# Two transfers of a weight stream cut into 120 and 8 rows, in a one-layer encoder kernel on eight cores

## The chip, the cores and the metric

The kernel runs on one Trainium2 chip, on 8 of its cores, as one program with other data on each. The metric is device time in microseconds of the slowest core. Each core has TensorE (PE), VectorE (DVE), ScalarE (ACT), GpSimd (POOL) and the queue of SyncE (SP), and 16 DMA engines that move data from HBM to the on-chip memory.

## What is computed

One layer of an encoder over 256 tokens of width 2048, all in float32:

```python
h = layer_norm(x, ln_in_g, ln_in_b)
y = hybrid_mixer(h, w_in[l], q_norm_g[l], w_uq[l], kv_norm_g[l], w_ukv[l], ...)
h = layer_norm(DEEPNORM_ALPHA * h + y, ln_mix_g[l], ln_mix_b[l])
y = peer_ffn(h, w_peer_q[l], peer_sub_keys[l], peer_u[l], peer_v[l])
h = layer_norm(DEEPNORM_ALPHA * h + y, ln_ffn_g[l], ln_ffn_b[l])
```

The mixer projects `h` with `w_in`, runs a diagonal state space model and latent attention side by side, and joins them:

```python
merged = jax.nn.sigmoid(g_attn) * (attn @ w_proj_attn) + jax.nn.sigmoid(g_ssm) * (ssm @ w_proj_ssm)
return merged @ w_out
```

The feed-forward part picks 16 experts for each token and each of 8 heads by product keys, and takes one row of `u_tab` and one of `v_tab` per expert:

```python
u = u_tab[et]
act = jax.nn.gelu(jnp.einsum('td,tkd->tk', xt, u))
return jnp.einsum('tk,tkd->td', gt * act, v_tab[et])
```

## The kernel before

Each core makes the output of 32 tokens. It reads all the weights itself, so that no core waits for another. The weights are cut into 123 units (`UNITS`): 122 of 128 rows by 2048 floats (1 MB, 8 KB in each row), and `kr`, half as large. A unit has a name of stage, block and part, such as ("proj_a", 0, 6). The stages that matter here are `proj_a` (the attention's output projection, parts 0 to 15), `out` (`w_out`, parts 0 to 15, right behind) and `peer` (the expert query).

The order of all work is written out in a string, `PLAN`, and every engine walks through the same list `STEPS`. A unit lies in one of 8 slots of 8 KB per partition named `ring`; between some time after the state space carries and the second peer block there are 6 more, named `extra`. The function `homes` gives each unit the slot that has been unused for longest; slot numbers 0 to 7 are `ring`, 8 to 13 `extra`. SP issues one DMA per unit, in the order of use (L432). Before each it waits, with the semaphore `s_used` that PE counts up, until PE has used the unit that held the slot before. PE waits for a unit with `landed(u)`: the slot's own semaphore `s_land` has to reach 16 times the number of units that have come to that slot so far (`NTH_AT`). A DMA adds 16 to its semaphore when all of it has landed. Unit ("proj_a", 0, 6) goes to slot 11, the fourth of `extra`, and ("out", 0, 6) to slot 13, the last of them.

When the stream ends, the same slots take the expert rows: 64 gathers of 128 rows of 8 KB, issued by POOL (L685), 32 from the table `u` and 32 from `v`. DVE multiplies each `u` gather with `h_rep` (L1059), PE each `v` gather with the weights `wd` (L1406). A layer norm of 32 tokens ends the kernel (L869 to L882), and SP writes the output.

Of the kernel before, what the change touches and what calls it, by code (L numbers as in the profile page):

```python
# [32 lines left out]
P = 128  # L33
# [94 lines left out]
NUNIT = len(UNITS)  # L128
UNIT = {x: n for n, x in enumerate(UNITS)}
# [44 lines left out]
def homes():  # L174

    last, slots, before = [None] * SLOTS, [], []
    for u in range(NUNIT):
        fresh = [n for n in range(SLOTS) if last[n] is None and (n < RING or MORE_FROM <= u < MORE_UNTIL)]
        used = sorted((last[n], n) for n in range(RING if not MORE_FROM <= u < MORE_UNTIL else SLOTS)
                      if last[n] is not None)  # L180
        n = fresh[0] if fresh else used[0][1]
        slots.append(n)
        before.append(last[n])
        last[n] = u
    order = sorted(range(RING, SLOTS)) + sorted(range(RING), key=lambda n: last[n])
    return slots, before, order, last


HOME, UNIT_BEFORE, GATHER_HOME, LAST_UNIT = homes()
NTH_AT = [HOME[:u + 1].count(HOME[u]) for u in range(NUNIT)]  # L190

EARLY = {"ident": P, "fours": P, "twos": ROPE, "valid": TT, "ln_in": 2 * KC, "dskip": SC, "quarter": 4}
LATE = {"turn": T, "rope_own": ROPE}
# [8 lines left out]
def build(nc, a, out):  # L202
    with ExitStack() as ctx:
        def sem(name):
            return ctx.enter_context(nc.semaphore(name))

        def at(name, kib, shape, dt=F32, more=0):
            return nc.alloc_sbuf_tensor_at(name, shape, dt, offset=BASE + int(kib * 1024) + more)
# [19 lines left out]
        u = at("u", 128, [P, TT, SSM])  # L228
# [94 lines left out]
        s_land = [sem(f"unit_landed{i}") for i in range(SLOTS)]  # L323
# [63 lines left out]
        def unit_slot(u):  # L387
            return slots[HOME[u]]

        def landed(u):  # L390
            return s_land[HOME[u]], 16 * NTH_AT[u]

        def slot(g):
            return slots[GATHER_HOME[g % SLOTS]]
# [16 lines left out]
        @block.sync  # L411
        def _(sp):
            sp.dma_start(prm[:, 0:3, :], a["ssm_prm"]).then_inc(s_par, 16)
            for t in range(TT):
                sp.dma_start(x[:, t, :], a["x"][t]).then_inc(s_x[t], 16)
            sp.dma_start(early[:], a["early"]).then_inc(s_const, 16)
            sp.dma_start(ring[0][:], a["stream"][0]).then_inc(s_land[0], 16)
            sp.dma_start(bc_in[:], a["ssm_bc"]).then_inc(s_bc, 16)
            n = 0
            for u, (stage, b, p) in enumerate(UNITS):  # L420
                if UNIT_BEFORE[u] is not None:
                    sp.wait_ge(s_used, UNIT_BEFORE[u] + 1)
                elif HOME[u] == SLOTS - 1:
                    sp.wait_ge(s_bu, EIGHTS)
                elif HOME[u] >= RING:
                    sp.wait_ge(s_carry, SC)
                if u == 0:
                    n += 1
                elif stage == "kr":
                    sp.dma_start(unit_slot(u)[:, 0:KC * ROPE], a["kr"]).then_inc(s_land[HOME[u]], 16)  # L430
                else:
                    sp.dma_start(unit_slot(u)[:], a["stream"][n]).then_inc(s_land[HOME[u]], 16)  # L432
                    n += 1
            sp.wait_ge(s_rows, 2)
            sp.dma_start(out, res[:]).then_inc(s_outd, 16)
            sp.wait_ge(s_outd, 16)
# [632 lines left out]
        def _(pe):  # L1069
# [39 lines left out]
            for st in STEPS:  # L1109
                kind, *rest = st  # L1110
                if kind == "unit":
                    stage, b, p = rest
                    w = unit_slot(u_count)
                    if stage in ROWS:
# [3 lines left out]
                        if b == 0 and (stage, p) in needs:  # L1118
                            pe.wait_ge(*needs[stage, p])
                        pe.wait_ge(*landed(u_count))  # L1120
                        for j in range(4):
                            o = acc_now[TO * j:TO * (j + 1), :]
# [13 lines left out]
                    elif stage == "ssm":  # L1136
# [3 lines left out]
                        elif p == 0:  # L1140
                            pe.wait_ge(s_turned, SC)
                        pe.wait_ge(*landed(u_count))
                        for t in range(TT):
                            for j in range(4):
# [4 lines left out]
                    elif stage == "kv":  # L1149
                        if p == 0:  # L1150
                            pe.wait_ge(s_cread, 4)
                        pe.wait_ge(*landed(u_count))
                        for t in range(TT):
                            for j in range(4):
                                last = pe.matmul(kvb[t][:], hT[:, 4 * p + j, t * P:(t + 1) * P],  # L1155
                                                 w[:, 512 * j:512 * (j + 1)], start=p == 0 and j == 0,
                                                 stop=p == 3 and j == 3)
                        last.then_inc(s_used, 1)
                    else:
                        o = next_small((stage, b, p))  # L1160
                        pe.wait_ge(*landed(u_count))

                        for k in range(KC):
                            r = slice(ROPE * (k % 2), ROPE * (k % 2) + ROPE)
                            last = pe.matmul(o[r, 0:T], w[:, ROPE * k:ROPE * (k + 1)], hT[:, k, :], start=k < 2,
                                             stop=k >= KC - 2)
                        last.then_inc(s_small, 1)
                        pe.wait_ge(*made((stage, b, p)))
                        pe.sem_inc(s_used, 1)
# [366 lines left out]
```

## Time and profile before

| | us |
|---|---|
| median of 3 runs | 611.74 |
| lowest, highest | 611.58, 613.38 |
| the profiled execution | 613.71 |
| its span, slowest core (5) | 611.8 |
| its other cores | 607.0 to 611.0 |

The profile follows one execution. The span goes from the first to the last instruction of the slowest core; the execution's own time of 613.71 us has about 1.9 us around it. Of the span PE is busy for 65%, DVE 36%, POOL 33%, ACT 13%. A table of windows lists busy time of each engine in a stretch, and at its end three numbers: the granted clock of TensorE, the DMA share, and GB/s. The DMA share is the mean busy share of the core's 16 DMA engines: 1.00 is all 16 at work, 1/16 is 0.06. A packet is counted in the window in which it starts, so a short window can stand slightly above 1.

### The profile page before, as it was taken

The numbers are of one execution on the slowest core, as the hardware profiler recorded it, in microseconds if no ns is written. First come the engines' busy times: TensorE is split into PE (matmuls) and PEld (weight loads), VectorE is DVE, ScalarE is ACT, GpSimd is POOL, SyncE is SP. The second block draws the span as 40 slices with busy tenths as digits, with TensorE's granted clock in tenths as the row PEclk, the third lists the DMA queues.
The fourth block names the chain that finished last, engine by engine and source line by source line (L and its number), as shares of the span: only waits on it lengthen the run. The fifth ranks groups of instructions, "written<-read, shape, count | busy, mean of one in ns | idle before, by whom it ended". The sixth has DMA issues, their size and how long they took to land.

```text
span 611.8 us, 5638 instructions; the slowest of 8 cores (607.0 to 611.8 us)
## 1 busy us (share of the span) xinstructions
PE 394.6 (65%) x2152; PEld 153.2 (25%) x2152; DVE 218.5 (36%) x564; ACT 79.7 (13%) x152; POOL 203.8 (33%) x240
## 2 busy tenths in 40 slices
PE   0899979999899979786675558553016205403654
PEld 0534334356453335362110013222000000000000
DVE  6830100038795010100000031779995371273002
ACT  3601112100311243210010012011000000000000
POOL 0299898600055110000000000313554484475310
PEclk9988889899798989898865657775555555555565
DMA  8999999999999999999999999999999999999992
GB/s 237 341 341 313 334 338 342 341 344 322 338 344 339 339 348 322 336 339 349 344 343 325 341 343 346 346 337 315 338 336 333 342 335 336 343 336 337 335 334 84
DMA packets 28172, 200.89 MB, mean 328 GB/s; under 512 B 3273, under 2 KB 3529, under 8 KB 3826
## 3 DMA queue, kind: packets, MB, share of 16 engines
q1 hardware_dynamic: 18576, 132.10, 63.9%
q0 software_dynamic: 9216, 67.11, 32.5%
q10 hardware_dynamic: 354, 1.32, 0.6%
q8 instruction: 17, 0.28, 0.2%
q14 instruction: 9, 0.07, 0.0%
HBM read 200.26 MB, written 0.26 MB: 328 GB/s over the span
## 4 chain that ended last, share of the span: by engine, by line
PE 40%; DMA 22%; DVE 13%; POOL 11%; issue 11%; ACT 3%; SPq 0%; DVEq 0%; POOLq 0%; ACTq 0%
DMA extra<-in_stream 10%; PE bank L1145 10%; PE bank L1133 10%; POOL ring L685 7%; PE bank L1155 5%; POOL extra L685 4%; DVE junk L1059 4%; DMA ring<-in_stream 3%; DMA extra<-in_experts_v,idx 3%; DMA ring<-in_experts_v,idx 2%; PE bank L1235 2%; DMA x<-in_x 2%; PE bank L1320 1%; PE bank L1127 1%; PE bank L1304 1%
## 5 line engine op out<-in xcount | busy, mean ns | idle before, releaser
L685 POOL DMA_INDIRECT extra<-in_experts_u,idx x18 | 28.3, 1574 | 199.9 <-DVEq L1048 174.8
L1406 PE MATMUL bank<-ring,wd 128*32 128x512 f32 x160 | 38.7, 1061 | 48.5 <-DMA ring<-in_experts_v,idx 48.5
L1406 PE MATMUL bank<-extra,wd 128*32 128x512 f32 x96 | 22.0, 1006 | 67.3 <-DMA extra<-in_experts_v,idx 67.3
L1145 PE MATMUL bank<-ring,hT 128*128 128x512 f32 x128 | 62.9, 651 | 1.7 <-DMA ring<-in_stream 1.7
L1133 PE MATMUL bank<-ring,hT 128*32 128x512 f32 x376 | 56.5, 701 | 4.8 <-DMA ring<-in_stream 4.3
L1059 DVE SCALAR_TENSOR_TENSOR junk<-ring,h_rep 128x2048 f32<-128x2048 f32 x14 | 32.1, 2293 | 43.0 <-DMA ring<-in_experts_u,idx 41.9
L1059 DVE SCALAR_TENSOR_TENSOR junk<-extra,h_rep 128x2048 f32<-128x2048 f32 x18 | 41.2, 2292 | 9.1 <-DMA extra<-in_experts_u,idx 8.4
L685 POOL DMA_INDIRECT ring<-in_experts_v,idx x20 | 35.4, 1771 | 22.4 <-issue 18.7
L1145 PEld LDWEIGHTS bank<-ring,hT 128*128 128x128 f32 x128 | 25.7, 205 | 36.3 <-issue 35.4
L806 DVE TENSOR_TENSOR ssm_m<-bank,bb_rows 128x512 f32<-128x512 f32 x16 | 10.3, 684 | 64.1 <-PE bank L1235 63.9
L685 POOL DMA_INDIRECT ring<-in_experts_u,idx x14 | 16.7, 1192 | 30.5 <-issue 30.5
L666 POOL TENSOR_TENSOR xs<-z_own,turns 128x512 f32<-128x512 f32 x4 | 5.1, 1270 | 61.0 <-DVE z_own L863 61.0
L1406 PEld LDWEIGHTS bank<-ring,wd 128*32 128x32 f32 x160 | 4.0, 140 | 83.1 <-DMA ring<-in_experts_v,idx 54.6
L1133 PE MATMUL bank<-ring,mixT 128*32 128x512 f32 x72 | 16.5, 1006 | 12.0 <-DMA ring<-in_stream 11.3
L1406 PEld LDWEIGHTS bank<-extra,wd 128*32 128x32 f32 x96 | 2.5, 137 | 86.8 <-issue 61.1
L685 POOL DMA_INDIRECT extra<-in_experts_v,idx x12 | 16.8, 1396 | 22.3 <-issue 18.9
L1133 PEld LDWEIGHTS bank<-ring,hT 128*32 128x32 f32 x376 | 11.8, 120 | 27.9 <-issue 21.8
L618 POOL TENSOR_TENSOR tab_m<-powers,lam_pw 128x16 f32<-128x16 f32 (+6 forms) x14 | 10.2, 729 | 24.6 <-DVEq L746 23.5
L958 DVE SCALAR_TENSOR_TENSOR res<-res,bank 128x512 f32<-128x512 f32 x1 | 0.7, 689 | 48.9 <-PE bank L1133 48.9
L603 ACT ACTIVATE wgt<-dot 128x8 f32<-128x8 f32 x4 | 0.8, 208 | 132.5 <-DVE junk L1059 132.5
L869 DVE BATCH_NORM_STATS2 stats<-bank 128x6 f32<-128x512 f32 x1 | 0.7, 700 | 48.3 <-PE bank L1406 48.3
L1104 PE MATMUL bank<-early,x 128*128 128x128 f32 x32 | 5.7, 357 | 18.1 <-ACT x L463 18.1
(302 smaller groups left out, 635.8 us busy)
## 6 DMA issues: line engine op xcount, KB each, us to landing
ring<-in_stream SPq DMA_DIRECT2D x93, 1024.0 KB, 22.3
extra<-in_stream SPq DMA_DIRECT2D x29, 1024.0 KB, 30.2
x<-in_x SPq DMA_DIRECT2D x2, 1024.0 KB, 8.8
bc_in<-in_ssm_bc SPq DMA_DIRECT2D x1, 1024.0 KB, 15.3
keysT<-in_keysT ACTq DMA_DIRECT2D x1, 1024.0 KB, 11.2
ring<-in_kr SPq DMA_DIRECT2D x1, 512.0 KB
ring<-in_experts_v,idx POOLq DMA_INDIRECT x20, 14.9
extra<-in_experts_u,idx POOLq DMA_INDIRECT x18, 15.2
```

The costliest lines, as they stand in the source:

```text
L618: pool.tensor_tensor(m0, c, pc, ALU.mult)
L685: pool.indirect_dma_start(out=slot(g)[:], out_offset=None, in_=a["experts_" + w], in_offset=at_).then_inc(s_gath[g % SLOTS], 16)
L806: last = dve.tensor_tensor(m[c], v, b, ALU.mult)
L1059: dve.scalar_tensor_tensor(junk[:], slot(g)[:], 1.0, h_rep[:], ALU.mult, ALU.mult, accum_out=dot[:, b, i // 4, i % 4:i % 4 + 1]).then_inc( ...
L1127: last = pe.matmul(o[:, v], olT[:, p, TO * h:TO * (h + 1)], w[:, 512 * j + P * n:512 * j + P * (n + 1)], start=p == n == 0, stop=p == part ...
L1133: last = pe.matmul(o, source[stage](k), w[:, 512 * j:512 * (j + 1)], start=p == 0, stop=p == parts - 1)
L1145: last = pe.matmul(o[t][:], hT[:, 4 * p + j, t * P:(t + 1) * P], w[:, 512 * j:512 * (j + 1)], start=p == 0 and j == 0, stop=p == 3 and j == 3)
L1155: last = pe.matmul(kvb[t][:], hT[:, 4 * p + j, t * P:(t + 1) * P], w[:, 512 * j:512 * (j + 1)], start=p == 0 and j == 0, stop=p == 3 and j ...
L1235: last = pe.matmul(o[:, 64 * n:64 * (n + 1)].rearrange("p (a h) -> p a h", a=TT), powers[:, s, n % 2, :], u[:, :, 32 * s:32 * (s + 1)], st ...
L1304: pe.matmul(o, qaT[:, c, w], ckvT[:, c, :], start=c == 0, stop=False)
L1320: last = pe.matmul(o[:], ckv[:, t, c * P:(c + 1) * P], probsT[:, t, :], start=t == 0, stop=t == TT - 1)
L1406: last = pe.matmul(acc[0][TO * c:TO * (c + 1), :], wd[b % 2][:, i, :], slot(g)[:, 512 * c:512 * (c + 1)], start=False, stop=n == PAIRS * P ...
```

## The change

Two units are loaded by two DMAs each, one for rows 0 to 119 and one for rows 120 to 127. Both add 16 to the slot's semaphore, so the number of DMAs that have come to a slot is counted by a function, `landings`, in place of the list `NTH_AT`.

```diff
@@ -187,7 +187,15 @@
 HOME, UNIT_BEFORE, GATHER_HOME, LAST_UNIT = homes()
-NTH_AT = [HOME[:u + 1].count(HOME[u]) for u in range(NUNIT)]
+
+
+IN_TWO = {UNIT["proj_a", 0, 6], UNIT["out", 0, 6]}
+FIRST_ROWS = 120
+
+
+def landings(u):
+
+    return sum(2 if n in IN_TWO else 1 for n in range(u + 1) if HOME[n] == HOME[u])
...
@@ -388,7 +396,7 @@
         def landed(u):
-            return s_land[HOME[u]], 16 * NTH_AT[u]
+            return s_land[HOME[u]], 16 * landings(u)
...
@@ -428,6 +436,10 @@
                     n += 1
                 elif stage == "kr":
                     sp.dma_start(unit_slot(u)[:, 0:KC * ROPE], a["kr"]).then_inc(s_land[HOME[u]], 16)
+                elif u in IN_TWO:
+                    for r in (slice(0, FIRST_ROWS), slice(FIRST_ROWS, P)):
+                        sp.dma_start(unit_slot(u)[r, :], a["stream"][n][r, :]).then_inc(s_land[HOME[u]], 16)
+                    n += 1
                 else:
                     sp.dma_start(unit_slot(u)[:], a["stream"][n]).then_inc(s_land[HOME[u]], 16)
```

On SP's queue, around ("proj_a", 0, 6), there stood before (`extra_72` to `extra_77` are the six slots of `extra`, `ring_51` is a slot of `ring`; each row is one issue):

```order
L432 DMA extra_74<-in_stream 128x2048
L432 DMA extra_75<-in_stream 128x2048
L432 DMA extra_76<-in_stream 128x2048
L432 DMA extra_77<-in_stream 128x2048
L432 DMA ring_51<-in_stream 128x2048
```

and now:

```order
L444 DMA extra_74<-in_stream 128x2048
L441 DMA extra_75<-in_stream 120x2048
L441 DMA extra_75<-in_stream 8x2048
L444 DMA extra_76<-in_stream 128x2048
L444 DMA extra_77<-in_stream 128x2048
```

The issue for the fourth slot has become two that follow each other; all later ones stand one place further back. On the same queue, 14 units later, around ("out", 0, 6), there stood before:

```order
L432 DMA extra_75<-in_stream 128x2048
L432 DMA extra_76<-in_stream 128x2048
L432 DMA extra_77<-in_stream 128x2048
L432 DMA ring_51<-in_stream 128x2048
L432 DMA ring_52<-in_stream 128x2048
```

and now, with the waits of each row behind it (`unit_used` is `s_used`):

```order
L444 DMA extra_75<-in_stream 128x2048 [waits unit_used]
L444 DMA extra_76<-in_stream 128x2048 [waits unit_used]
L441 DMA extra_77<-in_stream 120x2048 [waits unit_used]
L441 DMA extra_77<-in_stream 8x2048
L444 DMA ring_51<-in_stream 128x2048 [waits unit_used]
```

Here the last slot's issue has become two, of which only the first waits; the issues behind stand two places further back in all. PE, DVE, ACT and POOL have the same instructions in the same order as before.

## Rows read from the trace of the kernel before

**Rows 1.** The page's slices (40 equal ones) and its DMA queues.
```profile
DMA  8999999999999999999999999999999999999992
GB/s 237 341 341 313 334 338 342 341 344 322 338 344 339 339 348 322 336 339 349 344 343 325 341 343 346 346 337 315 338 336 333 342 335 336 343 336 337 335 334 84
...
q1 hardware_dynamic: 18576, 132.10, 63.9%
```

**Rows 2.** Windows by stage, core 5; at the end clock, DMA share, GB/s.
```profile
300.00:354.00 54.00, 32.87 (x142) 4.83 (x142) 1.39 (x2) 2.48 (x3) 0.00 (x0) 0.58 1.00 338
354.00:420.00 66.00, 41.12 (x230) 18.73 (x230) 36.24 (x165) 10.93 (x27) 8.86 (x9) 0.68 1.00 338
420.00:500.00 80.00, 18.38 (x76) 2.77 (x76) 58.06 (x85) 2.01 (x5) 43.69 (x26) 0.50 1.00 336
```

**Rows 3.** Chain that ended last, core 5: start us, us, what.
```profile
587.74 14.87 DMA ring<-in_experts_v,idx
...
608.54 0.75 DVE res L882
```

**Rows 4.** Windows at the end of core 5.
```profile
597.00:598.00 1.00, 0.66 (x4) 0.20 (x8) 0.00 (x0) 0.00 (x0) 0.00 (x0) 0.50 0.77 262
598.00:599.00 1.00, 1.00 (x8) 0.00 (x0) 0.00 (x0) 0.00 (x0) 0.00 (x0) 0.50 0.69 287
599.00:600.00 1.00, 0.28 (x4) 0.00 (x0) 0.00 (x0) 0.00 (x0) 0.00 (x0) 0.50 0.50 213
600.00:600.50 0.50, 0.33 (x4) 0.20 (x8) 0.00 (x0) 0.00 (x0) 0.00 (x0) 0.50 0.20 82
600.50:601.00 0.50, 0.50 (x4) 0.00 (x0) 0.00 (x0) 0.00 (x0) 0.00 (x0) 0.50 0.12 49
601.00:601.50 0.50, 0.50 (x8) 0.00 (x0) 0.00 (x0) 0.00 (x0) 0.00 (x0) 0.50 0.12 49
601.50:602.00 0.50, 0.50 (x4) 0.00 (x0) 0.00 (x0) 0.00 (x0) 0.00 (x0) 0.50 0.08 33
```

**Rows 5.** Spans of the two slowest cores.
```profile
core 3: 611.0 us, clock 0.727
...
core 5: 611.8 us, clock 0.734
```

**Rows 6.** Windows at the end of core 3.
```profile
600.50:601.00 0.50, 0.50 (x8) 0.00 (x0) 0.00 (x0) 0.00 (x0) 0.00 (x0) 0.50 0.15 66
601.00:601.50 0.50, 0.39 (x4) 0.00 (x0) 0.00 (x0) 0.00 (x0) 0.00 (x0) 0.50 0.08 33
```

**Rows 7.** SP: issues of L432 (ns min/median/max), and its longest wait in total.
```profile
L432 SPq DMA_DIRECT2D ring<-in_stream x92: 327/328/7538, 4.8 to 381.5; - x92
...
SPq L432 <- PE bank L1133: 169.2, 80, 15.2
```

**Rows 8.** DMA issues: count, KB each, median us to landing.
```profile
ring<-in_stream SPq DMA_DIRECT2D x93, 1024.0 KB, 22.3
extra<-in_stream SPq DMA_DIRECT2D x29, 1024.0 KB, 30.2
```

**Rows 9.** SP's timeline: start us, us, the two blocks with the changed units.
```profile
234.83 25.42 SPq L432 DMA_DIRECT2D extra<-in_stream  x6
...
278.95 15.45 SPq L432 DMA_DIRECT2D extra<-in_stream  x6
```

**Rows 10.** PE's timeline at the two units; in brackets idle time before, and releaser.
```profile
287.41 5.66 PE L1133 MATMUL bank<-extra,attT 128*32 128x512 f32 x32
...
325.42 1.93 PE L1133 MATMUL bank<-extra,mixT 128*32 128x512 f32 x8 [1.15 <-DMA extra<-in_stream]
329.55 1.93 PE L1133 MATMUL bank<-ring,mixT 128*32 128x512 f32 x8 [2.19 <-DMA ring<-in_stream]
```

**Rows 11.** POOL's timeline: the first gather, the fifth, and the two after it.
```profile
391.15 1.12 POOL L685 DMA_INDIRECT extra<-in_experts_u,idx  x1 [174.84 <-DVEq L1048]
...
396.16 0.94 POOL L685 DMA_INDIRECT extra<-in_experts_u,idx  x1 [0.27 <-issue]
403.56 0.95 POOL L685 DMA_INDIRECT extra<-in_experts_u,idx  x1 [6.47 <-issue]
```

## The prediction, as it was made before the run

> **What bounds the kernel now.** I read the page's slices first. The DMA row stands at 9 tenths from the second slice to the last but one, while no compute engine does, and the GB/s row holds some 340 [rows 1]. The table by stages says the same more finely: DMA share 1.00 at 336 to 338 GB/s in each stretch from 300 to 500 us, though PE, DVE and POOL are busy in very different shares of them [rows 2]. So the 16 DMA engines never run out of work: the stream of weights (queue q1) and the gathers of expert rows follow each other without a gap. The chain of waits shows how this reaches the end: the last gather is issued at 587.74, lands 14.87 us later, and after it come only the last product on PE and the last layer norm, to the end of the span [rows 3]. The kernel ends about 9.2 us after its last DMA packet has landed, whatever PE does before.
>
> A unit of the stream is 128 rows of 2048 floats, so 128 packets of 8192 bytes, 8 on each of 16 engines. At 338 GB/s, one engine handles a packet in 16 x 8192 / 338 = 388 ns. Every transfer gives every engine the same number of packets, and whoever waits for it waits for the slowest engine. What the change can win is therefore how far the slowest engine stands behind when the last gather lands. The tail of the DMA share shows this. On core 5, the slowest, the share is full until 597, then 0.77, 0.69, 0.50 for three microseconds, then 0.20, 0.12, 0.12, 0.08 for half microseconds, and then nothing [rows 4]. The missing shares add up to 0.23 + 0.31 + 0.50 + 0.5 x (0.80 + 0.88 + 0.88 + 0.92) = 2.8 us. That is how far the average engine is ahead of the last, and the most that an even load could bring: 0.45% of the time. The same rows tell how far the second slowest is from the slowest. 49 GB/s in half a microsecond is 3 packets started, 33 GB/s is 2; one engine starts 1.3 in that time. Two engines are still at work until about 601.5, and one or two after that. So the last leads the last but one by 1 to 2 packets, 0.4 to 0.8 us. Core 3 is second in the table of cores, 0.8 us shorter [rows 5]; its last half microseconds with any start 4 and then 2 packets [rows 6], so two engines finish there nearly together.
>
> **The change, part by part.** *Packets.* Two units (proj_a part 6 and out part 6) give the last engine none of their 2 x 8 packets, 16 fewer. 16 x 388 ns = 6.2 us of that engine's time. The bytes stay the same, so the other engines take 16 packets more together: of each unit, 120 rows are 8 for each of 15 engines, as before, and the other 8 rows are one more packet on eight engines. Those eight get 2 packets more, 2 x 388 = 0.8 us; the seven others none. If the engine that is relieved is the slowest, it goes from last to far ahead (6.2 us, against 2.8 to the average), so it is over-relieved, and the last but one sets the end. On core 5 that is 0.4 to 0.8 us earlier if the last but one is among the seven, and 0.4 us earlier to 0.4 later if it is among the eight. On core 3 the two last are level: nothing is won with the seven, 0.8 us lost with the eight. The time is that of the slowest core, and core 3 stands 0.8 us below core 5, so it doesn't let the kernel win more than 0.8. The sum for the profiled execution is then between -0.8 and about +0.4; I take -0.4.
>
> *Two more issues on SP.* An issue takes 327 ns at its shortest and some take microseconds, when SP stands at a full queue [rows 7]. The two added issues need no wait of their own. Queued behind them on SP are the later unit issues, and who waits for those is PE. SP waits 169.2 us in 80 waits for PE alone [rows 7], and a unit lands 22.3 or 30.2 us (median) after its issue [rows 8], so some 7 to 10 transfers stand between an issue and its use. The issues of the two blocks of six that hold the split units lie at 234.83 and 278.95 [rows 9]. 0.33 us later at the tail of a queue of 22 us costs nothing; without that queue it would be 0.33 us a piece, 0.7 in all. At most a full queue counts the small transfer as a whole one, and SP then runs one transfer (3.1 us) less ahead: still hidden.
>
> *The landing of the two units.* PE takes the four units from proj_a part 5 in one run of 5.66 us with no idle time before it of its own [rows 10], so the first split unit has long landed: zero. For out part 6 PE waits 1.15 us for its DMA, and 2.19 us for the next one's [rows 10]. A ninth packet on eight engines lets this unit land up to 0.39 us later, and the next wait becomes shorter by as much; in the other direction, landings without the slowest engine may come 0.4 to 0.8 us earlier. Neither moves the end while the DMA share in the stretch after it is 1.00 [rows 2]: the engines' work, not PE, is next. If that cover went, it would be 0.4 us.
>
> *Waits.* The count that later users of the two buffers wait for grows by 16 with each split; no instruction is added on PE. Zero.
>
> *Gathers.* POOL issues five gathers 1.2 us apart (from 391.15) and then one per 3 to 7 us [rows 11]: about one for each that has landed. A slow engine holds POOL back here, but five gathers are 15 us of queue, and the lag seen at the end is at most some 5 us (597 to 602), so no engine runs dry and nothing is won beyond the end itself.
>
> **Forecast.** The profiled execution took 613.71 us (span 611.8); the runs have a median of 611.74 and reach from 611.58 to 613.38, so the profiled one lies at their upper edge. A change of -0.4 us put on the median gives 611.3 us: no difference that can be measured. A measurement of this kernel tells about 0.3%, 1.8 us, from no change.
>
> **Rivals.** *The last but one is among the eight (for instance its neighbour in slowness is an engine that gets the two extra packets).* Core 5 comes out at about its 611.8 and core 3 at 611.0 + 0.8 = 611.8: 0.0, so 611.7 us. For: eight of fifteen engines get the packets; the tail shows a pair of late engines on both cores [rows 4, 6]. Against: nothing. The Trainium skill, "DMA: Bandwidth & Descriptors", section "Latency and other measured facts", holds that DMA engines 7 and 15 are usually slower than the rest; if so the pair in the tail is this pair, 7 is among the eight, and the result is this rival's 611.7. The trace agrees that there are two late engines, and does not give their numbers.
>
> *The slowest isn't the last engine.* Then relief of that one is worth nothing, and the slowest has 0 or 2 packets more: 0 to +0.8 us, 611.7 to 612.5.
>
> *The gain is the whole imbalance.* If what is taken from the last engine speeds all others (they share one source of 338 GB/s and others starve when it catches up), or if without the profiler one engine lags alone, the end moves by the 2.8 us of the average lag, at least by 1.9: 608.9 to 609.8. For: the rate is the same 336 to 338 in these stages, which looks like one shared limit [rows 2]. Against: the two last engines on both slow cores are together within 0.8 us, so no single engine holds 2.8 us.
>
> *The split doesn't spread as it says (slower).* Place: the transfers of 120 rows at the two units. If the rows go not to 15 engines but to 8, these get 15 + 1 packets instead of 8, twice: 16 more, 16 x 388 ns = 6.2 us later for eight engines, while the others are early. If the others' pause gives the eight more of the shared rate, it is half of that. The end comes 3.1 to 6.2 us later, 614.8 to 617.9. It decides from 5 packets more on an engine that is among the last (5 x 388 ns = 1.9 us). No row shows a transfer of 120 rows. The Trainium skill, same page, section "Why a DMA increments its semaphore by 16 and not by 1", says that a transfer issued from SP uses the largest number of engines up to 16 that divides its rows, the lowest-numbered ones: 15 for 120 rows, 8 for 8 rows. By that rule this rival falls and the forecast's packet counts stand; no run here shows it yet.
>
> **Chances.** Forecast (-0.8 to -0.1) 0.38; among the eight (around 0) 0.24; slowest is another 0.17; whole imbalance 0.11; bad spread 0.10. Faster by over 0.3% is the fourth: 0.11. Slower by over 0.3% is the fifth: 0.10. Within: 0.79. The range takes in the first three and their scatter, as the runs before show it (up to 613.38), and below it ends where the whole imbalance begins, 609.8: 609.8 to 613.4.
>
> **What would show it.** In the profile after: q1 with the same bytes and packets; the SP row of L441 four times; the DMA share and GB/s of the stages unchanged. The tail of the DMA share on cores 5 and 3 is the judge: one late engine fewer, with an end 0.4 to 0.8 us nearer to the point where the share leaves 1, for the forecast; two as before for the second; a sharp fall from 1 to 0 for the whole imbalance; eight engines busy (share 0.5) over some microseconds for the bad spread. In the out stage, PE's waits of 1 to 2 us before each unit should stay. The prediction is wrong if the spans of all cores move by more than 1 us together: then the engine's lag acts during the stream, not only at its end.

## The result: slower by 1.0%, and the profile after

The changed kernel took 618.63 us (median of 9 runs, 617.83 to 619.98), the kernel before 612.58 us (median of 10, 611.58 to 613.51). The ratio is 1.0098, 95% interval 1.0087 to 1.0109: about 6 us more. The forecast was 611.3 us in a range to 613.4. In some executions one die runs slower than the other at a lower clock; the ratios leave these out, the medians don't.

In the page of the kernel after, the queues tell that the cut was made as it reads:

```profile
DMA packets 28186, 200.89 MB, mean 326 GB/s; under 512 B 3287, under 2 KB 3543, under 8 KB 3840
q1 hardware_dynamic: 18590, 132.10, 64.4%
q0 software_dynamic: 9216, 67.11, 32.0%
```

The bytes are those of before [rows 1], and q1 has 18590 packets instead of 18576. The count fits one small packet for the semaphore from each engine that takes part in a transfer: a cut unit then has 15 + 8 of them instead of 16, so two cut units have 14 more. The Trainium skill's rule for the number of engines ("DMA: Bandwidth & Descriptors", section "Why a DMA increments its semaphore by 16 and not by 1") gives 15 for 120 rows and 8 for 8, and the count agrees. By the same section of the Trainium skill these are the lowest-numbered engines, so that the last got 16 packets of data less; the trace has no engine numbers to show it.

The table of cores shows that six of eight now stand above the slowest of before [rows 5]:

```profile
core 0: 614.4 us, clock 0.724
core 1: 613.7 us, clock 0.721
core 2: 614.8 us, clock 0.727
core 3: 615.2 us, clock 0.723
core 4: 615.3 us, clock 0.723
core 5: 611.5 us, clock 0.730
core 6: 608.8 us, clock 0.734
core 7: 615.2 us, clock 0.734
```

Where the time went stands in windows of 4 us (core 4, the slowest; as in [rows 2] the last two numbers are DMA share and GB/s):

```profile
264.00:268.00 4.00, 3.54 (x8) 1.27 (x8) 0.00 (x0) 1.02 (x2) 0.00 (x0) 1.00 0.98 330
268.00:272.00 4.00, 3.73 (x62) 3.76 (x63) 0.00 (x0) 0.17 (x1) 0.00 (x0) 1.00 1.03 233
272.00:276.00 4.00, 2.93 (x51) 2.77 (x48) 0.00 (x0) 0.00 (x0) 0.00 (x0) 1.00 0.99 209
276.00:280.00 4.00, 2.13 (x20) 1.54 (x19) 0.00 (x0) 0.00 (x0) 0.00 (x0) 0.83 1.02 307
280.00:284.00 4.00, 2.52 (x12) 1.17 (x16) 0.00 (x0) 1.19 (x2) 0.00 (x0) 0.50 1.02 397
...
320.00:324.00 4.00, 1.94 (x8) 0.20 (x8) 0.00 (x0) 0.00 (x0) 0.00 (x0) 0.50 1.05 236
324.00:328.00 4.00, 1.93 (x8) 0.20 (x8) 0.00 (x0) 0.00 (x0) 0.00 (x0) 0.50 1.00 209
328.00:332.00 4.00, 1.93 (x8) 0.20 (x8) 0.00 (x0) 0.00 (x0) 0.00 (x0) 0.50 1.02 279
332.00:336.00 4.00, 1.53 (x8) 0.20 (x8) 0.00 (x0) 0.00 (x0) 0.00 (x0) 0.50 1.01 393
```

On the same core SP issued the two cut units at:

```profile
251.33 0.74 SPq L441 DMA_DIRECT2D extra<-in_stream  x2
303.72 0.71 SPq L441 DMA_DIRECT2D extra<-in_stream  x2
```

Twice, some 17 us after SP has issued a cut unit, the rate falls to 233 or 236 and then to 209 GB/s, for about 8 us together, while the DMA share stays at about 1.00. The engines aren't short of work: each packet takes longer. 16 x 8192 / 209 is 627 ns a packet, against 388 ns before. Against 340 GB/s the first dip loses (107 + 131 + 33) x 4 KB, of which the next window gives back 57 x 4: 0.86 MB or 2.5 us. Over 256 to 356 us as a whole this core moves 321 GB/s and core 5 of the kernel before 341:

```profile
256.00:356.00 100.00, 68.85 (x445) 22.61 (x444) 2.08 (x3) 7.85 (x12) 0.00 (x0) 0.69 1.00 321
```

20 GB/s over 100 us at 341 is 5.9 us, as much as the medians differ (6.05 us). This core is the lowest of the eight, though. All eight have both dips and keep 321 to 332 GB/s over this stretch, against 339 to 341 before: on average 4.0 us by the same sum, where the spans of the two profiled executions are 4.6 us longer on average. Core by core the two don't agree (core 0 keeps 332, 2.6 us by the sum, and is 5.9 us longer). Before and behind, the rate is as before (339 GB/s from 200 to 260 us, 342 from 360 to 420). In the tail of the same core nothing was won either:

```profile
603.00:604.00 1.00, 0.30 (x4) 0.20 (x8) 0.00 (x0) 0.00 (x0) 0.00 (x0) 0.50 0.16 66
604.00:605.00 1.00, 1.00 (x8) 0.00 (x0) 0.00 (x0) 0.00 (x0) 0.00 (x0) 0.50 0.08 33
605.00:606.00 1.00, 0.63 (x4) 0.00 (x0) 0.00 (x0) 0.00 (x0) 0.00 (x0) 0.50 0.04 16
```

66 GB/s are 8 packets in a microsecond, 33 are 4, 16 are 2: one or two late engines are still there to the end, as in [rows 4].

### The profile page after: what moved, and what is told of

Same layout as the page of the kernel before. It is cut to its first block, busy times and chain, and to the rows that moved or that the text cites. A ratio compares the mean times of both kernels' runs of the same rounds, so it can differ in the third digit from the quotient of the medians.

```text
span 615.3 us, 5640 instructions; the slowest of 8 cores (608.8 to 615.3 us)
## 1 busy us (share of the span) xinstructions
PE 398.7 (65%) x2152; PEld 154.9 (25%) x2152; DVE 218.6 (36%) x564; ACT 80.0 (13%) x152; POOL 201.1 (33%) x240
## 3 DMA queue, kind: packets, MB, share of 16 engines
q1 hardware_dynamic: 18590, 132.10, 64.4%
## 4 chain that ended last, share of the span: by engine, by line
PE 40%; DMA 26%; DVE 12%; issue 10%; POOL 9%; ACT 3%; SPq 0%; DVEq 0%; POOLq 0%; ACTq 0%
PE bank L1157 10%; PE bank L1145 10%; DMA extra<-in_stream 10%; DMA ring<-in_stream 8%; DVE junk L1071 6%; POOL ring L697 5%; PE bank L1167 5%; POOL extra L697 4%; DMA extra<-in_experts_v,idx 2%; DMA ring<-in_experts_v,idx 2%; PE bank L1247 2%; DMA x<-in_x 2%; PE bank L1332 2%; PE bank L1139 1%; PE bank L1316 1%
## 5 line engine op out<-in xcount | busy, mean ns | idle before, releaser
L697 POOL DMA_INDIRECT extra<-in_experts_u,idx x18 | 29.9, 1663 | 203.7 <-DVEq L1060 179.7
L1157 PE MATMUL bank<-ring,hT 128*128 128x512 f32 x128 | 64.9, 668 | 2.2 <-DMA ring<-in_stream 2.2
L1145 PE MATMUL bank<-ring,hT 128*32 128x512 f32 x376 | 52.7, 660 | 10.6 <-DMA ring<-in_stream 9.8
L697 POOL DMA_INDIRECT ring<-in_experts_u,idx x14 | 14.1, 1004 | 33.5 <-issue 31.1
L1145 PE MATMUL bank<-extra,mixT 128*32 128x512 f32 x56 | 12.6, 991 | 11.8 <-DMA extra<-in_stream 11.8
L1145 PEld LDWEIGHTS bank<-ring,hT 128*32 128x32 f32 x376 | 10.3, 115 | 31.9 <-issue 22.5
```

The lines of the kernel that those rows point to most:

```text
L697: pool.indirect_dma_start(out=slot(g)[:], out_offset=None, in_=a["experts_" + w], in_offset=at_).then_inc(s_gath[g % SLOTS], 16)
L1145: last = pe.matmul(o, source[stage](k), w[:, 512 * j:512 * (j + 1)], start=p == 0, stop=p == parts - 1)
L1157: last = pe.matmul(o[t][:], hT[:, 4 * p + j, t * P:(t + 1) * P], w[:, 512 * j:512 * (j + 1)], start=p == 0 and j == 0, stop=p == 3 and j == 3)
```

## The experiments

Each is the kernel after with another list of pieces for the cut units. Written out, the edit that all of them share is:

```diff
-                elif u in IN_TWO:
-                    for r in (slice(0, FIRST_ROWS), slice(FIRST_ROWS, P)):
-                        sp.dma_start(unit_slot(u)[r, :], a["stream"][n][r, :]).then_inc(s_land[HOME[u]], 16)
+                elif u in IN_PIECES:
+                    for to, of in PIECES:
+                        sp.dma_start(unit_slot(u)[to, :], a["stream"][n][of, :]).then_inc(s_land[HOME[u]], 16)
```

and `landings` counts the pieces. Below, each shows its list. Ratios are to the kernel before, run on the same chip. "Rate" is the mean GB/s from 256 to 356 us on the slowest core of the profiled execution, where the kernel before had 341 and the kernel after 321. As the eight cores of one execution differ by up to 11 GB/s in the kernel after, small differences in this column say nothing.

| kernel | ratio, 95% interval | rate |
|---|---|---|
| kernel after | 1.0098 (1.0087 to 1.0109) | 321 |
| one unit cut | 1.0048 (1.0030 to 1.0066) | 333 |
| four units cut | 1.0212 (1.0177 to 1.0247) | 307 |
| 120 rows only | 1.0099 (1.0065 to 1.0133) | 316 |
| 112 and 16 rows | 1.0074 (1.0053 to 1.0096) | 317 |
| 64 and 64 rows | 1.0144 (1.0100 to 1.0189) | 315 |
| 8 x 16 neighbouring rows | 1.0109 (1.0065 to 1.0154) | 309 |
| 8 x 16, every eighth row | 1.0098 (1.0073 to 1.0123) | 312 |
| 8 x 16, read every eighth, written as neighbours | 1.0091 (1.0062 to 1.0119) | 317 |
| 8 x 16, read as neighbours, written every eighth | 1.0104 (1.0058 to 1.0151) | 302 |
| two halves of the columns | 0.9996 (0.9981 to 1.0012) | 337 |
| left columns whole, right in 64 + 64 rows | 1.0026 (1.0008 to 1.0044) | 327 |
| whole, read from rows two apart | 0.9992 (0.9981 to 1.0002) | 341 |
| lower 64 rows, every fourth | 0.9949 (0.9931 to 0.9968) | 338 |
| lower 64 rows, neighbours | 0.9968 (0.9952 to 0.9984) | 336 |
| upper 64 rows, every fourth | 1.0042 (1.0025 to 1.0060) | 324 |

**One unit cut.**

```diff
+IN_PIECES = {UNIT['out', 0, 6]}
```

> Only the out part 6 is cut into 120 and 8 rows, proj_a part 6 is whole again. The changed kernel runs at 210 to 240 GB/s for some 8 us at each of its two cut units, and loses about 3 us at each. Theory W (the way the cut transfer's packets are served is itself slow, at the place of each cut unit): one dip instead of two, at about 320 us, none at 270, and +3 us against before. Theory L (the load: some engines have two packets more and fall behind): less than 0.4 us over before, whatever the dips.

614.5 us against 610.98: +0.48%, half of the whole. Core 7, the slowest, in windows of 4 us:

```profile
268.00:272.00 4.00, 3.22 (x51) 2.94 (x47) 0.00 (x0) 0.60 (x1) 0.00 (x0) 1.00 1.01 334
272.00:276.00 4.00, 3.27 (x32) 1.35 (x35) 0.00 (x0) 0.60 (x1) 0.00 (x0) 1.00 0.96 346
320.00:324.00 4.00, 1.93 (x8) 0.20 (x8) 0.00 (x0) 0.00 (x0) 0.00 (x0) 0.50 1.01 193
```

The dip at 270 is gone with its cut, the one at 320 is there. The loss is local and some 3 us for each cut unit; theory L falls.

**120 rows only.**

```diff
+PIECES = [(slice(0, 120), slice(0, 120))]
```

> Both units load their first 120 rows only; rows 120 to 127 are left out, so each unit moves 8 packets of 128 less and the last 8 rows hold old data. Theory W1 (the 120 rows, given to 15 engines, are what is slow): both dips stay at 210 to 240 GB/s, +5 us against before (6 less 0.4 for the bytes left out). Theory W2 (the small transfer of 8 rows, on eight engines, is slow, or having two transfers for one unit): the dips are gone, 0 to -0.4 us against before.

617.7 against 610.98 us, ratio 1.0099: nothing comes back when the small transfer is gone, and there is but one transfer per unit. The 120 rows carry the loss.

**112 and 16 rows.**

```diff
+PIECES = [(slice(0, 112), slice(0, 112)), (slice(112, P), slice(112, P))]
```

> Both units are cut at 112 rows, so that both transfers, of 112 and of 16 rows, can go to all 16 engines, 7 and 1 packets each, and no engine has less than another. Theory W1a (15 engines instead of 16 are slow as such): no dip, 0 us. Theory W1b (rows are handed to the engines in another way than for 128 rows, so that engines get in each other's way when they write, whatever their number): dips remain, with packets of over 500 ns on average, +3 to +6 us. Theory L: 0 us.

616.64 us, ratio 1.0074. Core 6 in windows of 4 us:

```profile
264.00:268.00 4.00, 4.00 (x73) 4.00 (x70) 0.00 (x0) 0.00 (x0) 0.00 (x0) 1.00 1.06 285
268.00:272.00 4.00, 3.22 (x50) 2.98 (x47) 0.00 (x0) 0.60 (x1) 0.00 (x0) 1.00 1.02 178
272.00:276.00 4.00, 3.27 (x32) 1.15 (x34) 0.10 (x1) 0.60 (x1) 0.00 (x0) 1.00 0.95 217
```

The page counts 28204 packets, 32 more than before: two more full sets of 16, so all 16 engines take part in both pieces, 7 and 1 packets each. The dip is as deep as with 15 engines. It isn't the odd number of engines, and an even load costs as much as the relief of one engine. Between this kernel and the one after (1.0074 and 1.0098, intervals that overlap) no gain of the relief can be seen.

**64 and 64 rows.**

```diff
+PIECES = [(slice(0, 64), slice(0, 64)), (slice(64, P), slice(64, P))]
```

> Both units are cut in halves of 64 rows, 4 packets for each of 16 engines in each half. Theory W1a (15 engines as such) and theory L: 0 us. Theory W1b: if each half reaches only half of the ways into the on-chip memory (64 partitions), the rate is halved while they pass, 217 against 340 GB/s or about 1.7 us for each unit, +3 to +6 us in all; if the cut as such costs nothing, 0 us.

620.42 us, ratio 1.0144; only 4 runs, 617.33 to 625.3, and one of the widest intervals; without the longest the runs reach to 621.31. It is slow like the others, with a rate of 315. Whether it is slower than they are stays open.

**A table of four: rows that neighbour each other, or stand eight apart, in HBM and on chip.** These four ran on a chip on which the kernel before took 620.91 us.

```diff
+PIECES = [(slice(16 * i, 16 * i + 16), slice(16 * i, 16 * i + 16)) for i in range(8)]
```

> Both units are loaded by 8 transfers of 16 rows that follow each other (rows 0 to 15, 16 to 31, ...), one packet for each of the 16 engines. Theory W (the write side: the engines that write at one time share few ways into the on-chip memory; groups of four partitions share one, 32 apart share one too): 16 neighbouring partitions have 4 ways, a quarter of the rate, about 109 GB/s while a unit passes, 9.6 us for it instead of 3.1, so +10 to +20 us for the two, about twice the two halves' +8.9. Theory R (the read side: engines that read rows near each other or far from each other in HBM collide): can't be told from W by this one alone; it is the corner of a table of four. Theory N (each additional transfer has a cost): 14 transfers more, against 2 in the halves, would be +60 us.

626.75 us, ratio 1.0109.

```diff
+PIECES = [(slice(i, P, 8), slice(i, P, 8)) for i in range(8)]
```

> Both units are loaded by 8 transfers of 16 rows, each with every eighth row, in HBM and on chip: rows 0, 8, ..., 120 first. Same bytes, engines and number of transfers as with neighbouring rows. Theory W: 16 partitions at a distance of 8 have 8 ways, half the rate, like the two halves: +3 to +9 us, clearly less than with neighbouring rows. Theory N (number of transfers): equal to that with neighbouring rows.

627.15 us, ratio 1.0098.

```diff
+PIECES = [(slice(16 * i, 16 * i + 16), slice(i, P, 8)) for i in range(8)]
```

> Both units: every eighth row in HBM is written to 16 neighbouring partitions (rows of these two units land permuted, so the output is another). Theory W (write side): as with neighbouring rows on both sides, +10 to +20 us. Theory R (read side): as with every eighth row on both sides, less.

626.44 us, ratio 1.0091 (1.0062 to 1.0119).

```diff
+PIECES = [(slice(i, P, 8), slice(16 * i, 16 * i + 16)) for i in range(8)]
```

> Both units: 16 neighbouring rows in HBM are written to every eighth partition (rows of these two units land permuted). Theory W (write side): as with every eighth row on both sides, +3 to +9 us. Theory R (read side): as with neighbouring rows on both sides, more.

627.6 us, ratio 1.0104 (1.0058 to 1.0151). All four are the same, and the same as two pieces. The number of transfers is nothing (theory N falls: 8 per unit cost what 2 or 1 cost). But my price of theory W falls too: packets that press on a quarter of the ways didn't cost more than packets on half of them. So in these kernels the crowd within one transfer doesn't set the loss. What all slow kernels so far have in common is that no transfer of a cut unit had 128 rows; but none brought the unit as one transfer of 1 MB either, and the next kernels part the two.

**Cut by columns.** `PIECES` now holds rows and columns.

```diff
+PIECES = [((slice(0, P), slice(1024 * i, 1024 * i + 1024)),) * 2 for i in range(2)]
```

> Both units are cut by columns: twice 128 rows of 1024 floats, same bytes, packets of 4 KB, all 16 engines alike. Theory M (a transfer of 128 rows gives each engine rows that lie apart from every other engine's way into the on-chip memory; any other number of rows gives it rows on ways that other engines use, and packets wait there): both transfers have 128 rows, so no dip, within 1 us of before. Theory C (a unit that arrives as more than one transfer, or whose transfers are not 1 MB, is slow): dips as in the changed kernel, +5 to +6 us.

612.87 against 612.81 us, ratio 0.9996. Core 1 in windows of 4 us:

```profile
268.00:272.00 4.00, 2.49 (x30) 1.68 (x29) 0.00 (x0) 1.19 (x2) 0.00 (x0) 1.00 0.96 225
272.00:276.00 4.00, 4.00 (x52) 1.64 (x48) 0.69 (x1) 0.00 (x0) 0.00 (x0) 1.00 1.00 401
...
316.00:320.00 4.00, 1.29 (x13) 0.36 (x16) 0.00 (x0) 0.00 (x0) 0.00 (x0) 0.90 0.98 294
320.00:324.00 4.00, 3.15 (x16) 0.20 (x8) 0.00 (x0) 0.00 (x0) 0.00 (x0) 0.50 1.00 331
```

At each unit one window is low, 225 and 294 GB/s, and the first is followed by 401; the other seven cores have the same short dips. Theory M had expected no dip at all, so that part missed, and these short ones aren't explained. They cost no time that can be measured: a unit in two transfers is free if each has 128 rows. Theory C, which expected +5 to +6 us, falls.

**Left columns whole, right columns in 64 + 64 rows.**

```diff
+PIECES = [((slice(0, P), slice(0, 1024)),) * 2] + [((slice(64 * i, 64 * i + 64), slice(1024, SW)),) * 2 for i in range(2)]
```

> Both units: the left 1024 columns as one transfer of 128 rows, the right 1024 as two of 64 rows. Theory M: only half of the bytes go to other ways, so half of the loss, +2 to +4 us, and dips half as deep or half as long. Theory C: the full +6 us or more (three transfers).

614.62 us, ratio 1.0026: 1.6 us, between nothing and the full loss, though less than half of it.

**Read side alone.** The units stay whole (`PIECES` is one piece, all 128 rows); each reads every second row of two units.

```diff
-                        sp.dma_start(unit_slot(u)[to, :], a["stream"][n][of, :]).then_inc(s_land[HOME[u]], 16)
+                        sp.dma_start(unit_slot(u)[to, :], a["stream"][n:n + 2].rearrange("u p c -> (u p) c")[0:2 * P:2, :]).then_inc(s_land[HOME[u]], 16)
```

> Both units stay whole transfers of 128 rows, but read every second row of two units in HBM (so these two units hold other weights): only the read side differs from before. Theory M (the write side, ways into the on-chip memory): no dip, 0 us. Theory R (which rows of HBM an engine reads decides): dips and +3 us or more.

611.43 against 611.51 us, ratio 0.9992. Core 1, where the cut units would have stood:

```profile
268.00:272.00 4.00, 3.57 (x63) 3.41 (x62) 0.00 (x0) 0.00 (x0) 0.00 (x0) 1.00 0.98 328
320.00:324.00 4.00, 1.07 (x8) 0.16 (x8) 0.00 (x0) 0.00 (x0) 0.00 (x0) 0.81 1.02 340
```

No dip. That the rows lie two apart in HBM doesn't matter here.

**Half a unit in transfers of eight rows.** Three kernels, each of which leaves out the other half of both units, with the same number of bytes and transfers. q1 has 18544 packets in all three, 32 less than before: 128 packets of data less (64 rows of each unit), and 16 transfers with 8 semaphore packets each in place of two with 16, 96 more. So each transfer is on eight engines.

```diff
+PIECES = [((slice(c, c + 29, 4), slice(0, SW)),) * 2 for c in (0, 1, 2, 3, 32, 33, 34, 35)]
```

> Both units load only their first 64 rows (rows 64 to 127 are left out and hold old data), by 8 transfers of 8 rows: partitions c, c+4, ..., c+28. Eight rows can go to eight engines, one row each. The Trainium skill's page SBUF State Buffer, section on the DMA port swizzle, puts partitions 4j to 4j+3 and the same plus 32 on one way, and its page on DMA gives engine j just these rows of a 128-row transfer. If engines are numbered from 0 and each is free on its own way, theory M expects no dip: 64 rows less in all, and each of the eight engines has its 8 packets per unit as before: 0 to -2 us. A dip here as deep as with neighbouring rows would speak against ways into the memory as the cause.

```diff
+PIECES = [((slice(8 * i, 8 * i + 8), slice(0, SW)),) * 2 for i in range(8)]
```

> The same first 64 rows by 8 transfers of 8 rows, but neighbouring ones: partitions 0 to 7, 8 to 15 and so on (rows 64 to 127 left out). Same bytes, engines, packets and number of transfers as with every fourth partition. Theory M: each transfer's eight packets press on two ways, and the dips are there, +3 us or more above every fourth. Otherwise the two are equal.

```diff
+PIECES = [((slice(64 + c, 64 + c + 29, 4), slice(0, SW)),) * 2 for c in (0, 1, 2, 3, 32, 33, 34, 35)]
```

> Both units load only their rows 64 to 127 (the others are left out), by 8 transfers of 8 rows, every fourth partition: 64+c, 68+c, ... The kernel that did the same with rows 0 to 63 took 0.9949 of before. Eight rows go to eight engines, the same ones for both. Theory M1 (a packet is slow when its way is one that another engine's packets of the neighbouring transfers use, so what counts is whether each engine stays on its own way): in this half these engines are on the ways of the other eight, so dips, and 2 to 4 us more than the lower half, near 1.000. Theory M2 (packets collide only within one transfer): its eight packets have eight ways, no dip, 0.995 as the lower half.

Every fourth row of the lower half: 610.09 against 612.81 us, ratio 0.9949. Every fourth row of the upper half: 614.15 against 611.51 us, ratio 1.0042. Same transfers, 64 partitions further on, and 0.93% or 5.7 us apart. The windows of the lower half (core 2):

```profile
268.00:272.00 4.00, 4.00 (x74) 4.00 (x70) 0.00 (x0) 0.00 (x0) 0.00 (x0) 1.00 0.97 311
272.00:276.00 4.00, 2.49 (x27) 1.53 (x27) 0.00 (x0) 1.19 (x2) 0.00 (x0) 1.00 1.00 344
320.00:324.00 4.00, 1.93 (x8) 0.20 (x8) 0.00 (x0) 0.00 (x0) 0.00 (x0) 0.50 1.02 354
324.00:328.00 4.00, 3.12 (x16) 0.41 (x16) 0.00 (x0) 0.00 (x0) 0.00 (x0) 0.50 0.99 332
```

and of the upper half (core 1):

```profile
268.00:272.00 4.00, 4.00 (x70) 3.88 (x67) 0.00 (x0) 0.00 (x0) 0.00 (x0) 1.00 1.03 231
272.00:276.00 4.00, 2.21 (x26) 1.69 (x23) 0.00 (x0) 1.14 (x2) 0.00 (x0) 1.00 1.02 221
320.00:324.00 4.00, 1.03 (x8) 0.20 (x8) 0.00 (x0) 0.00 (x0) 0.00 (x0) 0.54 1.05 248
324.00:328.00 4.00, 1.11 (x12) 0.20 (x8) 0.00 (x0) 0.00 (x0) 0.00 (x0) 0.50 1.00 217
...
332.00:336.00 4.00, 2.96 (x16) 0.40 (x16) 0.00 (x0) 0.00 (x0) 0.00 (x0) 0.50 1.01 416
```

No loss shows in the lower half: 0.51% less is 3.1 us, the time of the 1 MB left out. The upper half lost as much as two fully loaded cut units do. On the reading that both use the same eight engines (the lowest-numbered ones, by the section of the Trainium skill named above), these write freely to partitions 0 to 63 in steps of four and slowly to those 64 further on. This is what theory M1 foresaw and M2 did not. The two also read other rows of HBM; that this isn't the cause rests on the kernel of the read side and on the table of four.

Neighbouring rows in the lower half took 611.03 us, ratio 0.9968: 0.2% above every fourth row, by intervals that just overlap, where I had expected 3 us or more. That size missed. The dips that were expected are there, though, at both units on all eight cores, shorter than in the kernel after and largely given back behind (core 5):

```profile
264.00:268.00 4.00, 3.35 (x55) 3.38 (x57) 0.00 (x0) 0.55 (x1) 0.00 (x0) 1.00 1.00 276
...
320.00:324.00 4.00, 1.94 (x8) 0.20 (x8) 0.00 (x0) 0.00 (x0) 0.00 (x0) 0.50 1.00 244
324.00:328.00 4.00, 1.93 (x8) 0.20 (x8) 0.00 (x0) 0.00 (x0) 0.00 (x0) 0.50 1.01 373
328.00:332.00 4.00, 1.93 (x8) 0.20 (x8) 0.00 (x0) 0.00 (x0) 0.00 (x0) 0.50 1.01 418
```

With every fourth row of the same half no window of any core is below 305 GB/s from 260 to 348 us. So within one half, too, it matters which rows go together.

**Four units cut.**

```diff
+IN_PIECES = {UNIT['proj_a', 0, 6], UNIT['proj_a', 0, 14], UNIT['out', 0, 6], UNIT['out', 0, 14]}
```

> Four units are cut into 120 and 8 rows in place of two: proj_a parts 6 and 14, out parts 6 and 14; the last engine gets 32 packets less. Theory M: about 3 us for each, +12 us, ratio about 1.019, with four dips. If the loss were that of a single place or of an engine that falls behind once, +6 us as with two.

624.21 against 611.51 us, ratio 1.0212: +12.7 us, 3.2 for each unit. Core 1, one window from each of the four dips:

```profile
272.00:276.00 4.00, 2.29 (x28) 1.84 (x31) 0.00 (x0) 1.20 (x2) 0.00 (x0) 1.00 1.05 207
300.00:304.00 4.00, 1.88 (x8) 0.20 (x8) 0.00 (x0) 0.00 (x0) 0.00 (x0) 0.50 1.01 217
328.00:332.00 4.00, 1.76 (x8) 0.16 (x8) 0.00 (x0) 0.00 (x0) 0.00 (x0) 0.77 1.01 217
356.00:360.00 4.00, 1.94 (x8) 0.20 (x8) 0.00 (x0) 0.00 (x0) 0.00 (x0) 0.50 0.99 225
```

No kernel that computes the whole reference was faster than before; the cut by columns is equal to it.

## Why the prediction was wrong

**What bounds the kernel: right.** The DMA engines stayed at a share of 1.00, and the loss of rate between 256 and 356 us came out at the end: 4.0 us by the rate and 4.6 us by the spans, averaged over the eight cores.

**The packets: right in number but for the small ones.** 14 more semaphore packets, which the prediction had not counted ("the same bytes and packets"), say 15 and 8 engines. The relief of the last engine by 16 packets follows from that, and wasn't seen by itself.

**The step that failed: "16 x 8192 / 338 = 388 ns" for every packet of the cut units.** I multiplied moved packets by the price of a packet in a transfer of 128 rows, and held the rest of the two transfers to be "8 for each of 15 engines, as before". They were as many as before, but, on the reading given below, not the same ones: an engine's 8 rows of 120 aren't the 8 rows that it has of 128. While they pass, a packet takes 627 ns at the lowest rate, and those of the units beside them are slowed too, 8 us long. A loss of 3 us for each cut unit stands where the prediction had a gain of a fifth of a microsecond. The prediction said itself that no row shows a transfer of 120 rows; its cost had to be bounded from above, not taken from the 128-row transfers. In its forecast the profiled execution (613.71 us) is put at the upper edge of the runs; it lies 0.33 us above the highest. That changes nothing here.

The prediction's sign of being wrong, that the spans of all cores move by more than 1 us together, came for seven of eight cores: they are 1.3 to 8.2 us longer, core 5 is 0.3 us shorter. What it was to mean, one engine's lag that acts during the stream, isn't what the runs show: with all engines loaded alike (112 + 16) the loss is the same in kind.

**What is slow, as far as it is shown.** Shown: it isn't the read side as far as tried (reading rows two apart, 0.9992; the table of four); it isn't the number of engines (112 + 16), of transfers (8 x 16, 120 alone) or the balance of load; two transfers of 128 rows cost no time; and for transfers of eight rows on eight engines it depends on which partitions they write: every fourth of the lower half is free, every fourth of the upper half is not, and neighbours in the lower half have short dips. The reading that fits is that each engine in a 128-row transfer writes only through its own way into the on-chip memory, so 16 engines use 16 ways and never meet. On this reading a cut by rows slows its unit and the ones beside it because engines are sent to ways that others are using. The Trainium skill says this in two places: "SBUF — State Buffer", section "Door 1: The DMA port swizzle", puts partitions 4j to 4j+3 and those 32 further on one port and those 64 further on another; "DMA: Bandwidth & Descriptors", section "The descriptor swizzle", gives engine j of a 128-row transfer just the rows of one port. The lower and the upper half agree with both, 0.9949 and 1.0042, and so do the dips with neighbouring rows, which put four engines on one port. That the waiting is at these ports is argued from that, not seen: the trace has no engine numbers. The Trainium skill's page "SBUF — State Buffer", section "Can I just issue two DMAs to hit both halves?", has the rule that spoke against this change, that only one transfer over all 128 partitions reaches all ports; the 64 + 64 rows agree (1.0144). I had not weighed it.

**Not settled.** The sizes. Packets crowded on a quarter or on half of the ports cost the same; the half in columns cost 1.6 us and not 3; neighbours in the lower half cost 1.2 us more than every fourth row, and not 3. The short dips with the cut by columns don't fit the reading at all. Why a dip lasts 8 us and mostly ends at some 3 us of loss whatever the pattern isn't explained.

**The gain of the relief: not seen.** The forecast was -0.8 to -0.1 us. The kernel with an even load (112 + 16) is at 1.0074, the one with the relief at 1.0098. The tail of the kernel after still has late engines. Whether the last engine was ever the late one was not tried with transfers of 128 rows, which always give all 16 engines the same.

**The rivals.** "The split doesn't spread as it says" foresaw 614.8 to 617.9 us by 16 extra packets on eight engines. It came near the time, by luck: the packet count contradicts it, and the DMA share during the dips is 1.00, not 0.5. "Whole imbalance" fell. The other two can't be told apart under a loss of 6 us.

**The small terms.** Two more issues on SP, the landings and the waits cost nothing that can be measured: eight issues per unit (14 more in all) were no slower than two, and the cut by columns, with the same two additional issues and waits as the change, is at 0.9996.

## What to carry to other kernels

In a stream that keeps all DMA engines busy, keep every transfer at 128 partitions; if a transfer must be cut, cut the columns, which was free here (0.9996), and not the rows, which cost 2.3 to 4.4 us per 1 MB unit in every kernel that loaded both units whole and cut them by rows alone. A packet's price holds for the shape of transfer that it was read from: before moving a few rows to balance engines, ask which rows each engine then writes. A DMA share of 1.00 with fewer GB/s means slow packets, and short windows find them where a page of 40 slices shows only one low number.

## What the runs showed of the hardware

A unit that is cut by rows slows its neighbours too. One cut unit is 1 MB, 3.1 us at 338 GB/s; the dip lasts 8 us at 200 to 240 GB/s, so the units in flight with it are slow as well. Behind its two dips core 4 of the kernel after moves 397 and 393 GB/s for 4 us, more than the 340 it keeps for the rest of the stream, and so gets a part of the loss back.

How much it gets back differs from core to core. With every fourth row of the upper half, core 3 has the dips of the others (223 GB/s from 268 to 272 us, 229 from 316 to 320), but moves 406 and 420 GB/s from 276 to 284 us and 412 to 424 from 324 to 336 us. Its mean from 256 to 356 us is 340, as before, and its span 603.7 us, the shortest of the eight; core 0, with a mean of 330, has 612.0. So a dip by itself isn't a loss, and the mean over a longer stretch has to be read beside it. Why core 3 got back more wasn't looked for.
